# Two-layer streaming encoder on 8 cores: the sample's 32-row products placed side by side in the array, and a changed order of steps

### What does this kernel compute?

```python
# layer 0; h = rmsnorm(x), D = 1024, pooling width 512, attention width 512
proj = h @ w_in                                   # u, q, k, v, g_pool, g_att: 512 columns each
pool_out = multi_scale_pool(u, ...)               # trailing means of 2/4/8/16 rows, minus the row, mixed
att      = band_attention(q, k, v, table)         # own 64-frame chunk and the 8 before; sample: 512 cached rows + 32
mixed = concatenate([pool_out * silu(g_pool), att * silu(g_att)])
x = x + rmsnorm(mixed @ w_out)

# layer 1; 4 heads of 256
q, k, v, o, z, gates = split(h @ w_in)            # 1024 columns each, 8 for the gates
(C, n, m), hc = mlstm_chunk((C, n, m), (q, k, v, ig, lf))   # matrix memory, carried from chunk to chunk
out = layernorm(hc) * gain * sigmoid(o) * silu(z)
x = x + rmsnorm(out @ w_out)
```

### What was edited?

The sample's products share one set of stationary rows per step of the sum: in layer 0 V, k, u and ga become one step with four matmuls per 128 rows of the sum, written to rows 0, 32, 64 and 96 of one bank; the two halves of the output become one step with two. In layer 1 k and v (four halves) become one step, o and z one, out one. What empties a bank reads its 32 rows, and the bank is free when all its parts are read. Beside that the lists of steps change: in the head the loads of the weights q, u, gp, ga and of the constants stand later; h, its load and its transpose for group 10 move from round 1 to the end of round 0, and the others of round 1 and later shift within the round; in the last round the layer-1 items, the residual loads (xq) and the outputs are interleaved otherwise; in layer 1 some preparations of h stand elsewhere.

```diff
@@ plan: outputs of the sample, round 0, last round, rounds 1 to 6
+            if item[1] == "s":
+                step("out", "s", 1)
+                after(1, "y", "s", 0)
+                after(1, "y", "s", 1)
...
-        ahead = [("call", ("xq", g))] if m == NMT - 1 else []
+        ahead = [("call", ("xq", g))] if m == NMT - 1 and j >= 2 else []
...
-            items = items[2:] + [("s_tok", "ga"), ("call", ("sq", 8), ("xq", "s"), ("xq", 0))] + q[:1] + ...
+            items = items[2:] + [("call", ("sq", 8), ("xq", "s"), ("xq", 0))] + q[:1] + ...
...
-            items += gp[1:2] + [("call", ("wo", 2), ("wo", 3))] + gp[2:] + [("call", ("sq", 11))]
+            items += gp[1:2] + [("call", ("wo", 2), ("wo", 3))] + gp[2:] + [("call", ("sq", 11), ("h", 10), ("ld", 12), ("hT", 10))]
...
-            outs[4:4] = [("call", ("xq", 4 * r - 2))]
-            outs[7:7] = [("call", ("xq", 4 * r - 1))]
-            line = items[:2] + go + items[2:] + [("call", ("wl", "o"), ("wl", "z"))] + outs + mixes + [("mend0",), ("call", ("wl", "v"))] + go + kq + kq + go + kq + kq
+            xqs = [[("call", ("xq", 4 * r - 2 + i))] for i in range(4)]
+            line = items[:2] + go + items[2:] + [("call", ("wl", "o"), ("wl", "z"))] + outs[:4] + go + kq + xqs[0] + outs[4:6] + kq + xqs[1] + outs[6:]
+            line += kq + mixes[:2] + xqs[2] + kq + mixes[2:] + xqs[3] + [("mend0",), ("call", ("wl", "v"))] + go
...
-            items += nxt["V"][:2] + [("out", "s", 0), ("out", "s", 1)]
+            items += nxt["V"][:2] + [("call", ("h", 11), ("ld", 13), ("hT", 11)), ("out", "s", 0)]
...
-        items.append(("call", ("h", g + 2), ("ld", g + 4), ("hT", g + 2)))
-        items += outs_of(r - 1, 1)
-        items.append(("call", ("h", g + 3), ("ld", g + 5), ("hT", g + 3)))
...
+            items += outs_of(r - 1, 1) + v[:half - 1] + [("call", ("xq", 4 * r - 2))] + v[half - 1:half]
+        else:
+            o = outs_of(r - 1, 1)
+            items += o[:1] + [("call", ("h", g + 2), ("ld", g + 4), ("hT", g + 2))] + o[1:] + v[:half - 1]
+            items += [("call", ("h", g + 3), ("ld", g + 5), ("hT", g + 3), ("xq", 4 * r - 2))] + v[half - 1:half]
@@ plan: the head (w0: load of a weight; consts: mask, bias)
     first(0, 2)
-    step("w0", "q")
-    step("w0", "u")
     first(1, 3)
...
-    step("w0", "gp")
-    step("w0", "ga")
...
     step("sq", 5)
+    step("w0", "q")
...
-    dense(("s_tok", "V"))
...
     step("ld", 8)
+    step("consts")
     step("sq", 7)
+    step("w0", "u")
+    step("w0", "gp")
+    step("w0", "ga")
...
-    dense(("s_tok", "kt"))
...
-    dense(("s_tok", "ut"))
+    dense(("s_tok", "V"))
+    step("s_tok", "kt")
+    step("s_tok", "ut")
+    step("s_tok", "ga")
+    after(1, "s_gate", ("s_tok", "ga"))
@@ l1_order, the sample's chunk
+        if c == "s":
+            for x in (("o", c, 1), ("z", c, 0), ("z", c, 1)):
+                seq.remove(x)
+            i = seq.index(("o", c, 0)) + 1
+            seq[i:i] = [("o", c, 1), ("z", c, 0), ("z", c, 1)]
@@ pe0
-                        tok(s, s[1], hTs, NS)
+                        for kc in range(8):
+                            for n, what in enumerate(("V", "k", "u", "ga")):
+                                i = e.matmul(out=bank(s)[32 * n:32 * n + NS, :], lhsT=hTs[:, kc, :], rhs=w0(what)[:, kc, :], start=kc == 0, stop=kc == 7)
...
-                        out_proj(s, s[2], lambda kc: mixS[:, kc, :], NS)
+                        for kc in range(8):
+                            for hf in range(2):
+                                i = e.matmul(out=bank(s)[32 * hf:32 * hf + NS, :], lhsT=mixS[:, kc, :], rhs=W[:, 3, kc, hf * 512:(hf + 1) * 512], start=kc == 0, stop=kc == 7)
@@ pe1
+                    elif s in (("k", "s", 0), ("o", "s", 0), ("out", "s", 0)):
+                        kinds = {"k": ("k", "v"), "o": ("o", "z"), "out": ("out",)}[kind]
...
+                        for kc in range(8):
+                            x = outT[:, kc, 0:NS] if kind == "out" else hT1("s")[:, kc, 0:NS]
+                            for n in range(2 * len(kinds)):
+                                i = e.matmul(out=ring(s)[32 * n:32 * n + NS, :], lhsT=x, rhs=w1(kinds[n // 2])[:, kc, n % 2 * 512:(n % 2 + 1) * 512],
+                                             start=kc == 0, stop=kc == 7)
```

More of the change, by code:

```diff
@@ L332, in plan @@
     dense(("V", 0, 0))
-    first(2, 6)
+    step("sq", 2)
+    step("sq", 3)
+    step("h", 2)
+    step("ld", 6)
+    turned(2)
     dense(("V", 0, 1))
-    first(3, 7)
-    step("consts")
     step("sq", 4)
-    step("h", 4)
+    step("h", 3)
+    step("ld", 7)
+    turned(3)
     dense(("V", 0, 2))
     step("sq", 5)
+    step("w0", "q")
+    step("h", 4)
+    dense(("V", 0, 3))
     step("h", 5)
-    dense(("V", 0, 3))
     banks.ring(("s_hT",))
     step("s_hT")
-    dense(("s_tok", "V"))
     turned(4)
@@ L370, in plan @@
         dense(("k", 1, c))
+    for c in range(4):
+        dense(("q", 0, c))
     step("e4")
     step("s_bias")
-    for c in range(4):
-        dense(("q", 0, c))
     step("wu", "u")
@@ L402, in plan @@
         spread = len(groups) + 1
+        beside = 0.0
         for n, (hp, j) in enumerate(groups):
@@ L412, in plan @@
                     pv(*pending.pop(0))
+                beside = 0.0
             goal = total * (n + 1) / spread + (1.6 if r + 1 == NMT else -0.2)
-            while items and done < goal:
+            while items and (done < goal or beside < 1.5 and pending and pending[0][2] == 0):
                 done += cost(items[0])
+                beside += cost(items[0])
                 dense(items.pop(0))
+            beside = 0.0
             if pending:
@@ L472, in tile_chunks, with s1_base @@
     return ["s"] if r == "s" else list(range(4 * r, 4 * r + 4))
+def s1_base(key):
+    if key[1:2] != ("s",):
+        return key
+    return {"k": ("k", "s", 0), "v": ("k", "s", 0), "o": ("o", "s", 0), "z": ("o", "s", 0), "out": ("out", "s", 0)}.get(key[0], key)
 DENSE = ("q", "gate", "k", "v", "o", "z", "out")
@@ L493, in put @@
         kind = s[0]
-        if kind in DENSE or kind in ("ctr", "cin", "S", "gT"):
+        beside = s1_base(s) != s
+        if (kind in DENSE or kind in ("ctr", "cin", "S", "gT")) and not beside:
             banks.ring(s, layer=1)
@@ L500, in put @@
         order.append((1, s))
-        if kind in DENSE:
+        if kind in DENSE and not beside:
             passed()
@@ L546, in chunk @@
         if c == "s":
-            seq += [("cin", 3), ("cin", 4)]
+            seq += [("cin", i) for i in range(5)]
         seq += gates("gm")
@@ L594, in l1_order @@
     yield
-    for s in (("k", 0, 0), ("k", 0, 1)):
+    for s in (("k", 0, 0), ("k", 0, 1), ("q", 0, 0), ("q", 0, 1)):
         put(s)
@@ L858, in w_of, with s_base, s_rows, rows @@
                 return S["d_wout"].at(3) if kind == "out" else S["v_w"].at(kind)
+            def s_base(key):
+                return ("s_tok", "V") if key[0] == "s_tok" else ("out", "s", 0) if key[:2] == ("out", "s") else key
+            def s_rows(key):
+                i = ("V", "kt", "ut", "ga").index(key[1]) if key[0] == "s_tok" else key[2]
+                return bank(s_base(key))[32 * i:32 * i + NS, :]
+            def rows(key, nt):
+                return s_rows(key) if nt == NS else bank(key)[0:nt, :]
             def ring3(key, n):
-                return bank(key)[0:n, :].rearrange("p (n x) -> p n x", n=8)
+                return rows(key, n).rearrange("p (n x) -> p n x", n=8)
             def acc(n, i0, i1):
@@ L982, in step @@
                         i.then_inc(*S["pe_bank"].tick(s))
-                    elif kind == "s_tok":
+                    elif kind == "s_tok" and s[1] == "V":
                         q.wait_ge(*S["v_hT"].at("s"))
-                        tok(s, s[1], hTs, NS)
+                        for what in ("V", "k", "u", "ga"):
+                            q.wait_ge(*w_of(what))
+                        need_free(s)
+                        for kc in range(8):
+                            for n, what in enumerate(("V", "k", "u", "ga")):
+                                i = e.matmul(out=bank(s)[32 * n:32 * n + NS, :], lhsT=hTs[:, kc, :], rhs=w0(what)[:, kc, :], start=kc == 0, stop=kc == 7)
+                        i.then_inc(*S["pe_bank"].tick(s))
                     elif kind == "s_mix":
@@ L1022, in step @@
                         i.then_inc(*S["pe_pv"].tick("s"))
-                    elif kind == "out":
+                    elif kind == "out" and s[2] == 0:
                         q.wait_ge(*S["d_aTs"].at("s"))
                         q.wait_ge(*S["v_mix"].at("s"))
-                        out_proj(s, s[2], lambda kc: mixS[:, kc, :], NS)
+                        q.wait_ge(*w_of("out"))
+                        need_free(s)
+                        for kc in range(8):
+                            for hf in range(2):
```

(71 more changed lines are left out.)

31 lines of the change are left out of this document (14 added, 17 removed).

### What does the profiler show before the change?

One profiled execution on the slowest core, in us unless ns is written; L12 is line 12 of the kernel. 1 busy time (PEld: TensorE's weight loads), 2 busy tenths in 40 slices (PEclk: granted clock), 3 DMA queues, 4 the chain that ended last, 5 costly groups with the idle time before them and its releaser, 6 DMA issues.

```text
span 1518.4 us, 32371 instructions; the slowest of 8 cores (1509.8 to 1518.4 us)
## 1 busy us (share of the span) xinstructions
PE 1422.5 (94%) x10207; PEld 762.8 (50%) x10207; DVE 924.3 (61%) x2132; ACT 826.9 (54%) x1431; POOL 294.0 (19%) x551
## 2 busy tenths in 40 slices
PE   4999699999999999788999999999999999999995
PEld 2444244444444444344565656565655555554552
DVE  2456365655655556665666666657566666666664
ACT  4355365657565657455554645555556555454442
POOL 3133132414142303120111111111111111110101
PEclk9999899999999999898999999999999999999998
DMA  9937648494866567754544434352534233431223
GB/s 207 185 58 116 139 96 193 91 210 83 202 108 164 110 186 231 234 166 116 114 91 98 100 95 93 105 112 78 112 84 105 74 100 85 91 100 57 65 64 112
DMA packets 202296, 183.32 MB, mean 121 GB/s; under 512 B 156365, under 2 KB 167909, under 8 KB 201362
## 3 DMA queue, kind: packets, MB, share of 16 engines
q1 hardware_dynamic: 181986, 146.44, 37.8%
q0 software_dynamic: 20144, 34.81, 13.7%
HBM read 128.82 MB, written 50.79 MB: 118 GB/s over the span
## 4 chain that ended last, share of the span: by engine, by line
PE 80%; DMA 6%; DVE 4%; issue 4%; ACT 3%; POOL 2%; SPq 1%; DVEq 0%; ACTq 0%; POOLq 0%
PE pD L1750 29%; PE pD L876 13%; PE pD L1760 8%; PE pD L884 8%; PE pD L1729 5%; PE pD L891 4%; PE pS L939 3%; PE pN L1805 2%; DMA W<-h 2%; PE pN L953 2%; PE pS L1792 2%; DMA xr<-x1d 1%; DMA W<-w0in 1%; ACT ex L1119 1%; PE pD L1740 1%
## 5 line engine op out<-in xcount | busy, mean ns | idle before, releaser
L1750 PE MATMUL pD<-W,hTa 128*128 128x512 bf16 x1152 | 270.3, 384 | 6.3 <-DVE mixedT L1331 3.2
L1750 PE MATMUL pD<-W,hTb 128*128 128x512 bf16 (+1 forms) x960 | 222.6, 381 | 0.0
L876 PE MATMUL pD<-W 128*128 128x512 bf16 x896 | 207.5, 382 | 3.6 <-DVE W L1283 3.1
L1347 DVE TENSOR_TENSOR ex<-ex,E 128x512 bf16<-128x512 bf16 (+2 forms) x156 | 83.5, 536 | 163.2 <-ACT ex L1119 163.1
L1750 PEld LDWEIGHTS pD<-W,hTa 128*128 128x128 bf16 x1152 | 112.0, 99 | 130.3 <-issue 14.5
L1119 ACT ACTIVATE ex<-pS 128x1024 bf16<-128x1024 f32 (+3 forms) x156 | 154.2, 988 | 36.2 <-PE pS L939 33.6
L1750 PEld LDWEIGHTS pD<-W,hTb 128*128 128x128 bf16 (+1 forms) x960 | 91.7, 98 | 101.7 <-issue 3.8
L876 PEld LDWEIGHTS pD<-W 128*128 128x128 bf16 x896 | 84.1, 98 | 105.6 <-issue 15.6
L2132 DVE SCALAR_TENSOR_TENSOR Cf<-Cf,gsb,pN 128x257 f32<-128x257 f32 x256 | 112.2, 479 | 39.4 <-PE pN L1805 37.7
L884 PE MATMUL pD<-W 128*128 128x512 bf16 x480 | 115.2, 390 | 18.3 <-DMA W<-h 13.2
L2188 POOL TENSOR_TENSOR ln<-ln,nhalf 128x2 f32<-128x2 f32 (+1 forms) x66 | 47.0, 712 | 424.8 <-DVE ln L2110 424.8
(11 more groups left out here) (209 smaller groups left out, 2307.9 us busy)
## 6 DMA issues: line engine op xcount, KB each, us to landing
xq<-xp SPq DMA_DIRECT2D x32, 512.0 KB, 5.0
x1d<-xq SPq DMA_DIRECT2D x32, 512.0 KB, 4.8
xr<-x1d SPq DMA_DIRECT2D x32, 512.0 KB, 4.5
xq<-x1d SPq DMA_DIRECT2D x32, 512.0 KB, 4.8
yp<-xq SPq DMA_DIRECT2D x32, 512.0 KB, 2.6
xr<-xp SPq DMA_DIRECT2D x30, 512.0 KB, 6.4
w1b<-w1in POOLq DMA_DIRECT2D x48, 256.0 KB, 5.5
W<-w1b POOLq DMA_DIRECT2D x6, 2048.0 KB, 10.8
```

Source lines behind the costliest of these rows:

```text
L876: i = e.matmul(out=out, lhsT=w[:, kc, c * 128:(c + 1) * 128], rhs=rhs[:, kc, :], start=kc == 0, stop=kc == 7)
L1347: e.tensor_tensor(out=x, in0=x, in1=t, op=ALU.mult).then_inc(*S["v_PT"].tick(s[1:]))
L1750: i = e.matmul(out=ring(s)[0:nt, :], lhsT=hT1(c)[:, kc, 0:nt], rhs=w[:, kc, :], start=kc == 0, stop=kc == 7)
```

### What were the times without the change?

| what | before |
|---|---|
| time, median of 3 runs | 1521.66 us (1519.15 to 1523.16) |
| the profiled execution | 1519.95 us, span of its slowest core 1518.4 us |
| TensorE matmul busy | 1422.5 us, 94% |
| VectorE busy | 924.3 us, 61% |
| ScalarE busy | 826.9 us, 54% |
| granted TensorE clock, mean of the slowest core | 0.983 |
| chain that ended last | TensorE 80%, DMA 6%, VectorE 4%, no visible wait 4%, ScalarE 3% |
| TensorE waits, largest | 13.2 us in layer 0's token-wise products on a DMA that transposes h, 13.0 us in the head on ScalarE's h, 12.8 us in the state update on VectorE |

### Did it help?

New time over old: 1.0107, so slower.

| | before | after |
|---|---|---|
| time, median of 5 | 1519.38 us (1516.81 to 1523.16) | 1536.36 us (1532.33 to 1563.18) |
| ratio | | 1.0107, interval 1.0081 to 1.0133 |
| profiled execution, fastest and slowest core | 1509.8 and 1518.4 us | 1505.6 and 1530.8 us |
| median of its cores | 1513.7 us | 1515.5 us |

The kernel is 1.1% slower where 1.8% faster was forecast. In the profiled execution the median core lost 2 us and the slowest one 12: most of the loss is a spread between cores that the kernel before did not have. In four executions of the change the cores lie 25.2, 24.0, 27.3 and 18.5 us apart, and the cores above 1525 us are 6; 1, 3, 5 and 7; 3; 2 and 5.

What follows compares the result with a forecast made beforehand. The prediction took TensorE, busy for 94% of the span, to set the time. Its terms, 16 - 4 + 11 + 3 + 2 = 28 us saved, gave 1494 us, range 1477 to 1511.

Steps and rivals of the forecast that it cites:

- The sample's 32-column products run side by side and save 16 us of TensorE: Sample's token-wise products in both layers: overlapping in the array, 16 products take 10 to 12 us, not 27.7; 16 saved.
- Of the 16 us saved there, 4 come back: Layer 1's sample chunk, with VectorE and ScalarE work unchanged, and the head, losing filler, give back some 4 us.
- V of tile 2, a product in round 1, no longer waits 12.7 us for a transposed h, 11 saved: V of tile 2: transposed h of group 10 stands a round earlier, against a 12.71 us wait and half-pace matmuls; 11 saved.
- Key and query products as filler around the seam gain 3 us: Seam of the layers, TensorE busy 78.67 of 100 us: earlier residual loads and key/query filler save perhaps 3 us.
- The head, with its loads asked for later, gains 2: Head of the kernel, limited by loads: gains about 2 us.
- the case for slower: 32-column matmuls don't overlap, column steps cost 0.1 us for each of 128, head weights 5 us late: about 1530; chance 0.04.

### Why was the prediction wrong?

Forecast was 28 us faster (1494, range 1477 to 1511); measured was 1536.36 us against 1519.38, a ratio of 1.0107. The main cause is at the seam of the layers, where layer 0's attention ends and layer 1's first products begin. The new order starts the 2 MB load of layer 1's v weights 1.8 to 4.5 us behind the DMA transpose of h for layer 1's fourth chunk, h(3), for which the first gates wait, and the two delay each other: TensorE stands for 7.7 to 31.5 us, a long wait on some cores and a short one on others, and the time is that of the slowest core. With that load moved behind the first transpose of k, and nothing else, the wait was 3.8 to 5.5 us on all cores and the time that of the kernel before (ratio 1.0014, 0.9957 to 1.007). The second cause is the head, where the weights of u come 7 us late and every core starts its first round 9 us later: with the head's loads and h steps in the old order, and nothing else, the cores' median span was 1506.6 us against 1515.7 in the change, and the ratio 0.9989 (0.9922 to 1.0056). Undone alone, the two are worth about the same in the time of the slowest core; the seam widens the spread between cores, the head delays all of them. With both mended the kernel took 1511.83 us beside 1520.31, ratio 0.9945 (0.9928 to 0.9963). Even that is 8 us gained where 28 were forecast: of the 20 us still missing some 10 are the saving of the joined products, which mostly came back as waits, and the rest is spread over the smaller terms.

Point by point:

- *The sample's 32-column products run side by side and save 16 us of TensorE: right, and better than assumed.* 32 matmuls take 1.84 us, no more than 8 before; sixteen products of 1.83 us became five, 20 us less. Nothing was lost on weight loads or on switching, for which the prediction had set aside 1.3 to 3.3 us. There was luck in it: the forecast had only seen halves of the array's rows overlap (four score matmuls in 0.33 us), not parts of its columns. The Trainium skill, "TensorEngine Tiling (Array Packing)", section Key Properties, says that different tiles can load weights and multiply in parallel; the trace agrees.
- *Of the 16 us saved there, 4 come back: this step failed.* Nearly all came back. With the joined products alone the cores' median was 1510.4 us beside 1512.8, a gain of 2.4 and not 12. In layer 1 the saving is 12 us of matmuls, and keeping the products apart there cost nothing (with both causes above mended, ratio 0.9933 apart and 0.9945 joined). The kernel frees a bank only when its last part is read, and the readers are no faster: TensorE waits 4.1 us each for VectorE's reads of v's and z's parts in layer 1 (`wv`, `tz`), and 3.4 us in the head for its read of the gate's part (`gaS`). The Trainium skill, same page, section PSUM Bottleneck, says that after a fourfold speedup of TensorE the copy out of PSUM, where the banks lie, may become the bottleneck; the trace agrees, with these waits.
- *V of tile 2, a product in round 1, no longer waits 12.7 us for a transposed h, 11 saved: right in kind, less in size.* The wait is gone, but a later one on `att` grew to 4.4 us (core 6). From the first output product to round 6's end a core gains 8.1 us (median), 1.8 of them by the sample's joined output product.
- *Key and query products as filler around the seam gain 3 us: this step failed on the cores that set the time.* In the median core last round and seam together gain 2.7 us, and the attention ends 8 us earlier. But on two of the eight profiled cores they lose 9 and 17 us. The prediction looked at what fills TensorE, and not at which transfers now meet: before, the load of v's weights was over when the transpose was issued, and the transpose landed in 3.0 to 3.9 us instead of 7.1 to 30.8.
- *The head, with its loads asked for later, gains 2: this step failed, 9 lost.* The chance of it was seen, in the case for slower (weights of u, gp and ga late by 5 us), and was given too little weight. The weights of u came 7.0 us late. From 20 to 80 us the DMA engines of the kernel before were busy throughout (share 1.08 to 1.15), which would explain why a load asked for later also landed later; which of the head's moved steps costs how much was not tested.
- *The case for slower (about 1530 us) named the wrong main cause.* It took matmuls that don't overlap and empty the array; nothing of that is seen, so that its time is near the measured one is luck. Waits between transfers at the seam were in no case, and neither was the spread of the cores, though the time is that of the slowest.

### What carries over to other kernels?

Before moving a step in a static list, write down which transfers are in flight beside it: a large load that starts just behind a transpose on which TensorE waits can cost more than the filler brings, and only some of the cores pay. Joining small products in one bank removes matmul time but not reading time. It should pay where TensorE has other work in other banks until the last part is read; none of the runs here tried that. Where the metric is the slowest core, compare the spread of the cores as well as one core's profile.

### What did the runs show of the hardware?

- A transpose by DMA of 256 KB (h, 128 x 1024 bf16) landed in 3.0 to 3.9 us with no large load beside it (eight cores before), and in 7.1 to 30.8 us when a 2 MB load of weights started 1.8 to 4.5 us behind it. With the kernel that puts only the head back that makes sixteen cores: seven with a gap of 3.5 us or more landed in 7.1 to 8.1 us, nine with 3.2 us or less in 12.4 to 30.8. In the change the load itself ran for 7 to 32 us. On core 6 the DMA engines moved 68 to 335 KB in 2 us from 642 to 666 us, where they had moved 454 and 520 KB just before, and single 16 KB packets took up to 13.1 us, with a median of 0.62. Why the two hold each other up is not shown.
- Four matmuls of 32 columns each with the same stationary rows, into four parts of one bank, take the time of one: 32 matmuls in 1.84 us, 8 in 1.83.
- The granted clock fell to 0.50, the lower level of 1.2 GHz, behind some waits of TensorE. It was 0.50 from 73 to 76 us after a wait of 7.03 us; 0.50 from 1355 to 1364 us in the joined sample's chunk, after one of 1.94 us and through one of 4.14; and 0.50 from 1380 to 1382 us after one of 4.10, where 8 matmuls took 3.23 us instead of 1.83. After the wait of 3.41 us in the head it stayed at 1.00, and 8 matmuls took 1.89.
